# Two streams through gated MLA attention: the last query pairs, the latent transposes, the query weights and the scores of the new rows are rearranged

**Profiler page.** One profiled execution on the slowest core, in us unless ns is written; L12 is line 12 of the kernel. 1 busy time (PEld: TensorE's weight loads), 2 busy tenths in 40 slices (PEclk: granted clock), 3 DMA queues, 4 the chain that ended last, 5 costly groups with the idle time before them and its releaser, 6 DMA issues. The chain is left out here.

```text
span 2266.5 us, 33468 instructions
## 1 busy us (share of the span) xinstructions
PE 2211.7 (98%) x11745; PEld 1889.5 (83%) x11745; DVE 1123.8 (50%) x2603; ACT 942.3 (42%) x2193; POOL 208.9 (9%) x234
## 2 busy tenths in 40 slices
PE   8999999999999999999999999999889999999998
PEld 6888888888888888878889878888879999987887
DVE  5544545544545455553233434344457776765232
ACT  5444444444444444453233334333445555554111
POOL 0100000000000000000000002133210000000000
PEclk9999999999999999999999999999989999999999
DMA  4333333333333332425333322334321111121532
GB/s 171 106 106 101 105 102 99 101 95 104 108 103 99 99 97 94 117 82 161 124 105 106 102 74 95 132 123 133 105 65 47 60 55 46 51 66 57 166 126 88
DMA packets 106115, 225.27 MB, mean 99 GB/s; under 512 B 10384, under 2 KB 45456, under 8 KB 105920
## 3 DMA queue, kind: packets, MB, share of 16 engines
q1 hardware_dynamic: 106048, 224.35, 31.2%
HBM read 191.42 MB, written 32.89 MB: 99 GB/s over the span
## 5 line engine op out<-in xcount | busy, mean ns | idle before, releaser
L213 PE MATMUL bank<-b_whi,x_hi 128*128 128x512 f32 x1024 | 405.0, 396 | 10.4 <-DVE b_wlo L196 10.4
L213 PE MATMUL bank<-b_wlo,x_hi 128*128 128x512 f32 x1024 | 400.4, 391 | 0.0
L213 PE MATMUL bank<-b_whi,x_lo 128*128 128x512 f32 x1024 | 400.4, 391 | 0.0
L196 DVE SCALAR_TENSOR_TENSOR b_wlo<-b_raw,g_fox,b_whi 128x512 fp32r<-128x512 f32 x256 | 180.9, 747 | 140.8 <-ACT b_whi L183 140.2
L183 ACT ACTIVATE b_whi<-b_raw,g_fox 128x512 fp32r<-128x512 f32 x256 | 170.4, 714 | 156.5 <-PE bank L213 135.4
L213 PEld LDWEIGHTS bank<-b_whi,x_hi 128*128 128x128 f32 x1024 | 192.7, 188 | 47.5 <-DVE b_wlo L196 10.6
L213 PEld LDWEIGHTS bank<-b_whi,x_lo 128*128 128x128 f32 x1024 | 192.5, 188 | 41.5
L213 PEld LDWEIGHTS bank<-b_wlo,x_hi 128*128 128x128 f32 x1024 | 192.8, 188 | 35.9
L213 PE MATMUL bank<-m_whi,x_hi 128*128 128x512 f32 x320 | 125.8, 393 | 1.2 <-DVE m_wlo L196 1.2
L213 PE MATMUL bank<-m_wlo,x_hi 128*128 128x512 f32 x320 | 125.3, 392 | 0.0
L213 PE MATMUL bank<-m_whi,x_lo 128*128 128x512 f32 x320 | 125.1, 391 | 0.0
(11 more groups left out here) (479 smaller groups left out, 5016.2 us busy)
## 6 DMA issues: line engine op xcount, KB each, us to landing
b_raw<-w_fox SPq DMA_DIRECT2D x128, 512.0 KB, 3.5
m_raw<-w_mla SPq DMA_DIRECT2D x40, 512.0 KB, 3.4
c_raw<-w_out SPq DMA_DIRECT2D x32, 512.0 KB, 3.5
g_raw<-w_out SPq DMA_DIRECT2D x32, 512.0 KB, 3.5
f_raw<-w_ukv SPq DMA_DIRECT2D x16, 512.0 KB, 3.5
queries<-e_q SPq DMA_DIRECT2D x16, 480.0 KB, 3.7
f_q<-queries SPq DMA_DIRECT2D x16, 480.0 KB, 3.3
e_raw<-w_uq SPq DMA_DIRECT2D x16, 384.0 KB, 3.3
```

What stands on the lines that cost most here:

```text
L196: op = eng.scalar_tensor_tensor(lo[:, k, :], raw[:, k, :], self.gain[:, K:K + 1], hi32[:, k, :], ALU.mult, ALU.subtract)
L213: op = eng.matmul(out, a, w[:, k, :], start=(first and k == 0 and i == 0), stop=(last and k == self.kk - 1 and i == len(pairs) - 1))
```

**Timings so far.**

| what | value |
|---|---|
| time, median of 3 (range) | 2268.87 us (2267.14 to 2272.47) |
| profiled execution, its span | 2266.5 us |
| PE busy | 2211.7 us (98%) |
| VectorE, ScalarE, GpSimd busy | 1123.8, 942.3, 208.9 us |
| PE busy of 520 us, from 1190 to 1710 us | 494.28 us |
| PE busy of 100 us, 1600 to 1700 us | 83.64 us |
| PE busy of 100 us, 1800 to 1900 us | 100.00 us |
| granted TensorE clock, 1310 to 1320 us | 0.84 |
| granted clock, 1620 to 1630, 1640 to 1650, 1650 to 1660, 1660 to 1670 us | 0.87, 0.72, 0.84, 0.58 |
| granted clock, 1700 to 2000 us | 1.00 |
| key tile matmuls, 256 columns, start to start, in the middle of the head loop | 0.12 us |
| TensorE waits for split query weights in the last pair, 1612 to 1682 us | 1.0 us |
| one head: maximum of `sa` and `sb` on VectorE, both together; their merge | 0.96 us; 0.15 us |
| the same head: last exponential of these scores ends; TensorE begins with `pn` | 1823.08 us; 1824.21 us |

**Computes.**

```python
# layer 1 (FoX): h = rms(x); q, k, v, gate, f = h @ w_in; softmax(q k^T * scale + decay) v
#                x = x + (o * silu(gate)) @ w_out
# shared latent, once, from x after layer 1
ck = rms(x, g_kv) @ w_dkv                      # 2048 -> 512 + 64
c  = rms(ck[:512]); kr = rope(rms(ck[512:]))
kv = c_all @ w_ukv                             # 512 -> 16 heads x (128 + 128)
kn = rms(kv[:128]); v = kv[128:]
# layer 2 (MLA)
q_lat, gate = split(rms(x) @ w_in)             # 2048 -> 512 + 2048
q  = rms(q_lat) @ w_uq                         # 512 -> 16 heads x (128 + 64)
qn = rms(q[:128]); qr = rope(rms(q[128:]))
p  = softmax((qn kn^T + qr kr^T) * scale, masked by chunks of 64)
x  = x + ((p v) * silu(gate)) @ w_out
```

**Change tried.** In the query block the transposes of each latent go in two groups, behind unit 5 and behind unit 6, the rotary keys are turned in banks 7 and 5, and the normalising multiplications come one unit later. The query weights come in four units of one row block instead of two units of two, with two load buffers and four slots, and two units are split ahead of the step. The last two pairs of queries (heads 12 to 15) are no longer finished before head 0 is loaded: their norm, rotation and store are spread over heads 0 to 2 of the next block. One more unit of `Gd` moves into the end of the FoX output. In the FoX output and the final projection some splits move to another place in the order. For the new rows the high and low parts of the query lie side by side as 128 columns of one stationary operand, so a job has four matmuls instead of five (it now adds lo*lo too). ScalarE moves the lower 64 rows to SBUF, and VectorE adds them and takes the (negated) maximum in one instruction.

The diff, cut to its core:

```diff
@@ -244,6 +244,8 @@
         full = []
+        if self.order:
+            out = [out[i] for i in self.order]
         for i, (b, ks, s) in enumerate(out):
@@ -1024,7 +1026,7 @@
                         proj.split_hi(act_, 0)
-                    if h is None and (s == 0 or s > 5 and s % 5 == 1) and s // 5 + 1 < U - 1:
+                    if h is None and (s == 0 or s > 10 and s % 5 == 1) and s // 5 + 1 < U - 1:
                         proj.split_hi(act_, s // 5 + 1)
...
@@ -1470,13 +1476,13 @@
     BEHIND = {1: slice(15, 17), 2: slice(17, 19), 3: slice(19, 20)}
-    EARLY = 6
+    EARLY = 7
             self.T.act(act_, self.BEHIND.get(u - 1, slice(0, 0)))
-            if u == 4:
+            if u == 5:
                 self.act_step(act_, 3)
@@ -1585,7 +1591,7 @@
     pc = c.at("d_pc", [P, LT, PAST], F32, at0)
-    Ge = Gemm(c, "e", d["w_uq"], HEADS // 2, LT // UK, UK, 2 * BR, 1, S.ql, K.g_qa, place)
+    Ge = Gemm(c, "e", d["w_uq"], HEADS // 2, LT, 1, 2 * BR, 2, S.ql, K.g_qa, place, slots=4)
     assert place.cur[0] <= S.late_at
@@ -1609,8 +1615,10 @@
-    Tc = Transposer(c, "tc", raw, S.c, K.ident, LT, banks=(5, 6), smp_banks=(7,))
-    Tq = Transposer(c, "tq", raw, S.ql, K.ident, LT, banks=(5, 6), smp_banks=(7,))
+    Tc = Transposer(c, "tc", raw, S.c, K.ident, LT, banks=(5, 6), smp_banks=(7,), order=(0, 1, 4, 2, 3))
+    Tq = Transposer(c, "tq", raw, S.ql, K.ident, LT, banks=(5, 6), smp_banks=(7,), order=(0, 1, 4, 2, 3))
+    halves = {6: slice(0, 3), 7: slice(3, 5)}
+    kr_at = {(0, 7): (1, slice(0, SEQ), c.bank[7][0:ROPE, 0:SEQ]), (1, 1): (2, slice(SEQ + PAST, TIME), c.bank[5][0:ROPE, 0:NEW])}
     s = c.sem
@@ -1632,6 +1640,7 @@
     left = lambda G, n: range(fin.EARLY if (G, n) == (Gd, 0) else 0, G.units)
+    lead = lambda G: 2 if G is Ge else 1
     n_loads = 8
...
@@ -1766,16 +1776,11 @@
             pool.wait_ge(e_init.sem, N_INIT)
-            for g in range(N - 1):
+            for g in range(N - 2):
                 root(pool, g)
-                if g < N - 2:
-                    rotate_queries(pool, g)
-
-            def begin(pool):
-                rotate_queries(pool, N - 2)
-                root(pool, N - 1)
-            tail.pool_begin = begin
-            tail.pool_end = lambda pool: rotate_queries(pool, N - 1)
+                rotate_queries(pool, g)
+
+            tail.root, tail.rotate = root, rotate_queries
...
@@ -1838,25 +1842,27 @@
                         act_.activation(S.kr[0][ROPE:, SEQ:SEQ + PAST], pkr[:], ACT.Copy).then_inc(past_hi.sem, 1)
-                    if (G, n, u) == (Gm, 0, 6):
-                        Tc.act(act_)
-                        act_.wait_ge(kr_t.sem, 2)
+                    if (G, n) == (Gm, 0) and u in halves:
+                        Tc.act(act_, halves[u])
+                    if G is Gm and (n, u) in kr_at:
+                        i, cols, src = kr_at[n, u]
+                        act_.wait_ge(kr_t.sem, i)
                         for r in (slice(0, ROPE), slice(ROPE, 2 * ROPE)):
-                            act_.activation(S.kr[0][r, 0:SEQ], c.bank[5][0:ROPE, 0:SEQ], ACT.Copy)
-                            op = act_.activation(S.kr[0][r, SEQ + PAST:], c.bank[6][0:ROPE, 0:NEW], ACT.Copy)
+                            op = act_.activation(S.kr[0][r, cols], src, ACT.Copy)
                         op.then_inc(kr_hi.sem, 1)
-                    if (G, n, u) == (Gm, 1, 6):
-                        Tq.act(act_)
+                    if (G, n) == (Gm, 1) and u in halves:
+                        Tq.act(act_, halves[u])
                     if G is Gm and n >= 2 and u == 1:
                         act_squares(act_, 2 * n - 3)
-                    if G is Ge and n % 2 and u == 1:
+                    if G is Ge and n % 2 and u == 2:
                         act_squares(act_, n - 1)
-                    if (G, n, u) == (Ge, 7, 0):
+                    if (G, n, u) == (Ge, 7, 3):
                         act_.wait_ge(pc_in.sem, 16)
                 nxt, m = seq[j + 1] if j + 1 < len(seq) else (Gf, 0)
-                nxt.make_hi(act_, m, 0)
+                for k in range(lead(nxt)):
+                    nxt.make_hi(act_, m, k)
                 take(G, n)
@@ -1893,13 +1899,14 @@
                 for u in left(G, n):
-                    if u > left(G, n).start:
+                    if u >= left(G, n).start + lead(G):
                         G.make_lo(dve, n, u)
                         dve.tensor_reduce(ss[:, 0:TT], sq[:, :, 0:LAT], AX.X, ALU.add).then_inc(sums.sem, 1)
+                    if G is Gm and n < 2 and u == 3:
                         rst.wait(dve, n, 1)
@@ -1922,32 +1929,32 @@
                                           ALU.subtract).then_inc(past_lo.sem, 1)
-                    if (G, n, u) == (Gm, 0, 6):
-                        Tc.dve(dve)
-                        dve.wait_ge(kr_hi.sem, 1)
-                        dve.tensor_tensor(S.kr[1][0:ROPE, 0:SEQ], c.bank[5][0:ROPE, 0:SEQ],
-                                          S.kr[0][0:ROPE, 0:SEQ].bitcast(F32), ALU.subtract)
-                        dve.tensor_tensor(S.kr[1][0:ROPE, SEQ + PAST:], c.bank[6][0:ROPE, 0:NEW],
-                                          S.kr[0][0:ROPE, SEQ + PAST:].bitcast(F32), ALU.subtract).then_inc(kr_lo.sem, 1)
-                    if (G, n, u) == (Gm, 1, 6):
-                        Tq.dve(dve)
+                    if (G, n) == (Gm, 0) and u in halves:
+                        Tc.dve(dve, halves[u])
+                    if G is Gm and (n, u) in kr_at:
+                        i, cols, src = kr_at[n, u]
+                        dve.wait_ge(kr_hi.sem, i)
+                        dve.tensor_tensor(S.kr[1][0:ROPE, cols], src, S.kr[0][0:ROPE, cols].bitcast(F32),
+                                          ALU.subtract).then_inc(kr_lo.sem, 1)
+                    if (G, n) == (Gm, 1) and u in halves:
+                        Tq.dve(dve, halves[u])
                     if G is Gm and n >= 2 and u == 1:
                         dve_scale(dve, 2 * n - 3)
-                    if G is Ge and n % 2 and u == 1:
+                    if G is Ge and n % 2 and u == 2:
                         dve_sum_up(dve, n - 1)
-                    if (G, n, u) == (Ge, 7, 0):
+                    if (G, n, u) == (Ge, 7, 3):
                         dve.wait_ge(past_hi.sem, 2)
                 nxt, m = seq[j + 1] if j + 1 < len(seq) else (Gf, 0)
-                nxt.make_lo(dve, m, 0)
+                for k in range(lead(nxt)):
+                    nxt.make_lo(dve, m, k)
                 take(G, n)
-                if G is Ge and n % 2:
+                if G is Ge and n % 2 and n < N - 1:
                     dve_scale(dve, n - 1)
-            tail.dve_sums = lambda dve: dve_sum_up(dve, N - 1)
-            tail.dve_scale = lambda dve: dve_scale(dve, N - 1)
+            tail.dve_sums, tail.dve_scale = dve_sum_up, dve_scale
@@ -1967,17 +1974,23 @@
                         pe.wait_ge(normed.sem, 1)
-                        Tc.pe(pe)
-                        pe.wait_ge(Tc.lo_out.sem, len(Tc.jobs()))
+                        Tc.pe(pe, halves[6])
+                    if (G, n, u) == (Gm, 0, 6):
+                        Tc.pe(pe, halves[7])
+                        pe.wait_ge(Tc.lo_out.sem, 3)
                         pe.wait_ge(kr_done.sem, 1)
                         for t in range(NT):
-                            op = pe.transpose(c.bank[5][0:ROPE, t * P:(t + 1) * P], kr[:, t, :], K.ident[:, :])
+                            op = pe.transpose(c.bank[7][0:ROPE, t * P:(t + 1) * P], kr[:, t, :], K.ident[:, :])
                         op.then_inc(kr_t.sem, 1)
-                        pe.transpose(c.bank[6][0:ROPE, 0:NEW], kr[0:NEW, SM, :], K.ident[0:NEW, 0:NEW]).then_inc(kr_t.sem, 1)
+                    if (G, n, u) == (Gm, 1, 0):
+                        pe.wait_ge(Tc.lo_out.sem, 5)
+                        pe.transpose(c.bank[5][0:ROPE, 0:NEW], kr[0:NEW, SM, :], K.ident[0:NEW, 0:NEW]).then_inc(kr_t.sem, 1)
                     if (G, n, u) == (Gm, 1, 5):
                         pe.wait_ge(normed.sem, 2)
-                        pe.wait_ge(kr_lo.sem, 1)
-                        Tq.pe(pe)
+                        pe.wait_ge(kr_lo.sem, 2)
+                        Tq.pe(pe, halves[6])
+                    if (G, n, u) == (Gm, 1, 6):
+                        Tq.pe(pe, halves[7])
     return tail
@@ -2012,12 +2025,13 @@
         self.gate = place("f_gate", [P, TT, HD])
+        self.on = place("f_on", [NEW, HD])
         assert place.cur[0] <= S.gate_at
         self.qr = place("f_qr", [2 * ROPE, SEQ], F32R)
-        self.nqn = (place("f_nqnhi", [HD, NEW], F32R), place("f_nqnlo", [HD, NEW], F32R))
-        self.nqr = place("f_nqr", [2 * ROPE, NEW], F32R)
+        self.nqn = place("f_nqn", [HD, 2 * NEW], F32R)
+        self.nqr = place("f_nqr", [2 * ROPE, 2 * NEW], F32R)
         self.slot_at = place.cur[0]
...
@@ -2176,10 +2191,10 @@
             i = ("sa", "sb").index(name)
```

(100 more changed lines are left out.)

**Estimate beforehand.** TensorE was taken to bound the kernel, with only its starved seams to win. The terms 7.5 + 3 + 3 + 3 + 4.2 = 20.7 us gave 2248 us, range 2237 to 2260.

**Outcome.** The kernel now needs 1.2% less time.

| | before | after |
|---|---|---|
| time, median of 4 (range) | 2269.41 us (2267.14 to 2272.47) | 2244.55 us (2243.88 to 2244.68) |
| profiled execution, its span | 2266.5 us | 2242.7 us |
| ratio, 95% interval | | 0.988 [0.9868, 0.9893] |

The kernel became 24.9 us faster by the medians.

What follows compares the result with a forecast made beforehand.

Steps and rivals of the forecast that it cites:

- the clock: Slices behind the gaps, where the granted clock falls to 0.72, 0.84 and 0.58: fuller slices give back 3 us.
- the transposes: Both latents: transposing in two groups saves 2 us of the waits for c_lo, ql_lo and their neighbours.
- the reordered splits: Splits moved to another place in the order: they save 1 us of waits.
- the packed scores: Head loop: two of ten matmuls of 0.13 us go per head, 16 x 0.26 = 4.2 us gained.
- the start of the head loop: Largest seam: the 7.1 us wait falls to 1.5, the block boundary's 4.3 us to 2; together 7.5 us.
- the rotary query's wait: Start of the head loop, head 0: the 3.4 us wait stays, or grows by 0.5 us.
- The query weights: Waits for split query weights, 3.6 us and 1.0 more in the last pair: some 3 us go.
- a slack of 1.1 us: Head loop: the chain from sb to pn grows about 0.6 us against this slack, so this should hold.
- The one forecast way to a slower kernel: Head loop: sum with maximum much slower than 0.48 us, pn waits 1.5 us per head, 2272 us; slower overall 0.03.

**Why the prediction was right in the sum and wrong in a step.**

The forecast was 2248 us, within 2237 to 2260, and the kernel took 2244.55 us. The sum came out 4 us short because the terms for the clock, the transposes and the reordered splits were too small, while the term for the packed scores had the wrong sign. That errors in both directions left the sum so close is in part luck.

- **Main cause: the start of the head loop.** Of the 24.9 us, 15.7 us (12 to 20) came from finishing the last two query pairs inside the head loop, and most of that from one load that no longer stands behind a store. The forecast said that ScalarE stood there behind the load of head 2's weights, that this load was queued behind the store of the last query pair, and that TensorE's 7.1 us wait for an exponential hung on it. That was right. With that one load moved ahead in the kernel before, ScalarE's wait of 10.0 us and TensorE's of 7.1 us both vanished and the kernel took 2259.72 us for 2271.12 us, 0.9956 of the time. With all of the late pairs moved it took 2256.86 us, or 0.9931. ScalarE works in order, so whatever stood behind the wait for weights waited too. The Trainium skill, "TensorE: Matmul & The Clock Gate", section "Architectural detail: the array is 16× 32×32, not 1× 128×128", calls ScalarE's and VectorE's queues strict first-in first-out; the trace agrees, with 7.1 us of TensorE behind 10.0 us of ScalarE. The waits there fell from 14.8 to 6.4 us, or 8.4 us less, where 7.5 us less had been forecast, and the rotary query's wait grew by 0.6 us, where up to 0.5 had been forecast, with 0.8 us more one head later.
- **The clock: mechanism right, mis-sized.** The forecast gave the granted clock 3 us in all. At this seam alone the half-clock time fell from 20.6 to 3.4 us. Between the first tile of head 0 and its turned gate 11.2 us went, of which waits explain 10.5 - 4.0 = 6.5 us (the block boundary lies ahead of it) and the two matmuls 0.24 us. The other 4.5 us are left for the clock. Up to 0.16 x 10 = 1.6 us more came back where the transposes had stood and it had fallen to 0.84. Moving all of the late pairs alone gained 15.7 us (at least 12), where the waits there fell by 8.6 us, from 14.8 to 6.2, so the waits alone cannot be all of it. The same stretch fell by 11.5 us in that kernel with no matmul less, of which 6.5 us are waits.
- **The transposes: mis-sized.** The forecast gave them 2 us. Alone they gave 6.8 us, and their stretch shrank by 7.1 us. It had counted two waits of 1.0 us, for the low parts of the two latents. Four waits in that stretch went: 1.0 and 1.0, 1.4 us for the sample's latent, and 1.2 us for split weights that stood on VectorE behind the normalising multiplications, which the change moves one unit later. These are 4.6 us, and up to 1.6 us of the clock go on top. The last 0.9 us of the 7.1 are not traced.
- **The reordered splits: mis-sized.** The forecast gave 1 us. The FoX output took 221.5 us for 225.1, where a wait of 3.2 us for split output weights had stood at about 995 us and is gone. And the last head lost 2 us of waits. Those waits lie outside the stretches that had been read. No kernel ran with these splits alone, so this part is argued from the traces: the wait of 3.2 us stands in all five kernels with the old order of splits and in none of the three with the new one, which also share the moved unit of the latent's weights.
- **The query weights: 3 us lie inside the measured interval, for another reason than forecast.** The forecast said that some 3 us of the waits for split query weights go. Alone, the quarter steps gave 4.3 us (2.0 to 6.6). The old waits of 4.7 us did go, but new ones of 4.2 us came, for the sample's gated rows and an eviction, which the forecast put at nothing. The stage became 1.1 to 1.5 us shorter against three of four executions with half steps and 4.0 us against the fourth, and part of the gain is not accounted for.
- **The packed scores: wrong sign, the step that failed.** The forecast said that two of ten matmuls of 0.13 us go in each head, that the chain of copy, sum with maximum and exponentials grows by 0.6 us, and that a slack of 1.1 us before the transposes of the probabilities covers it. The first two hold: the jobs take 1.07 us for 1.31, and from the last matmul of the second score job (sb) to the end of the last exponential, with the reading of its sum, are 2.58 us for 2.06. The slack was measured to the wrong consumer. The transposes of the new rows' probabilities did start on time. But ScalarE makes the high part of the last prompt probabilities behind these exponentials, and it came 0.5 us later (3.24 us after the first matmul behind sb for 2.73). VectorE waits for it, and everything behind it on VectorE shifts by the same 0.5 us, the low part of the new rows' probabilities too, which their output on TensorE needs. Before, that split ended at 1826.61 us and the output began at 1826.86 us, 0.25 us behind it, with TensorE busy. After, these are 1829.22 and 1829.36 us, 0.14 us apart, with TensorE waiting. So some 0.1 us were to spare, and not 1.1. The output now starts 0.39 us late, and takes 0.09 us more up to the turned gate: 0.39 + 0.09 - 0.24 = 0.24 us in each head, and 25.34 us for 25.09. Over 16 heads that is, as an estimate, some 4 us lost where 4.2 us had been forecast as gained. With the scores as before and all else of the change kept, TensorE's waits there were gone, the distance was 25.09 us again and the kernel took 2241.67 us, about 3 us less than the full change. The intervals of the two ratios overlap, so it is the distance that shows the loss. Moving VectorE's gate scaling behind the late split did not help: the distance became 25.67 us, as the next split was held up by 0.57 us in every head.

The one forecast way to a slower kernel, a slow sum with maximum, was wrong in its cause: that operation took 0.45 us and 0.13 us for reading its result, where one maximum had taken 0.44 to 0.45 us. What lengthened the chain is above all the copy ahead of it on ScalarE, 0.94 us for both halves, of which the second, 0.41 us, stands between the last matmul of sb and the sum.

**What to carry to other kernels.**

A load that is issued behind a wait for a store should be asked what stands behind its own consumer: here one load behind a store cost about 10 us (7 to 13), through ScalarE's order and then through the clock. Count a gap on TensorE together with the granted clock of the slices behind it, and look at the whole trace for waits that the change touches, not only at its largest stage. When an operation's chain grows while TensorE is fed without a gap, follow the engines that run it through all their later work in the cycle: the slack is that of the tightest later consumer, not of the next one.

**What the runs showed that was not expected.**

The same wait of 3.2 us in the FoX output, in code that was the same in both kernels, left the clock at 1.00 in two profiled executions and lowered it in three. First the kernel before, then the one in which only the last query pairs are moved:

```profile
995.00:1005.00 10.00, 7.58 (x38) 6.14 (x39) 6.48 (x10) 1.78 (x5) 0.00 (x0) 1.00 0.34 107
```

```profile
995.00:1005.00 10.00, 6.80 (x23) 5.36 (x24) 7.25 (x12) 2.59 (x5) 0.00 (x0) 0.66 0.38 120
```

At 0.66 TensorE started 23 matmuls in 10 us, at 1.00 it started 38, and the FoX output took 227.8 us for 225.1. So a stage can differ by 2.7 us between executions without any change in it, and this is worth knowing before small differences of stages are read.

Loading 128 stationary columns took 0.19 us and 64 took 0.13 to 0.14 us, with no effect on the spacing of the 288-column matmuls, 0.13 us in both. The Trainium skill, "TensorE: Matmul & The Clock Gate", section "LDWEIGHTS (loading the stationary operand)", gives a load as its columns / 1.2 in ns. An estimate by it is 53 ns for 64 columns more, and the trace agrees with that difference, 0.05 us. For the whole load of 128 columns the estimate is 107 ns, and here the trace differs, with 0.19 us.
